# High and low inputs side by side in one 512-column matmul

## The edit

Where the input has 256 tokens, `side_by_side` takes the place of `project`: one matmul takes the high and the low half of an input tile, 512 columns in two stretches, against the high weights, and a second one of 256 columns the low weights against the high half. An output tile fills a bank: its left half holds high x high + low x high, its right half high x low. Whoever takes the sum adds both halves. `residual_sums` does so in two VectorE instructions a tile in the place of `residual_bank`; in the second block's feed-forward ScalarE copies the right half out, VectorE adds the left half, and one more VectorE instruction computes relu times the sum. Banks hand over one tile each instead of two.

```diff
+            def both(high, low):
+                return bass.AP(tensor=high.tensor, offset=high.offset,
+                               ap=[list(high.ap[0]), [low.offset - high.offset, 2], [1, S]])
+
+            def side_by_side(n, src, kt=KD, ready=None):
+                for i in range(n):
+                    wh, wl = grid(take(kt, 2 * P), kt, 2 * P)
+                    tiles = ([bank(), bank()],) if ready is not None and i == 0 else ([None], [None])
...
+                        for k in range(kt):
...
+                            high = src.high[:, k, 0:S]
+                            two = both(high, src.low[:, k, 0:S])
+                            for j, b in enumerate(group):
+                                m = j + n_group
+                                c = slice(P * m, P * m + P)
+                                out = b[:].rearrange("p (a n) -> p a n", a=2)
+                                if k == 0:
+                                    mm(out, wh[:, k, c], two, start=True, stop=False)
+                                    mm(b[:, 0:S], wl[:, k, c], high, start=False, stop=False)
+                                else:
+                                    mm(b[:, 0:S], wl[:, k, c], high, start=False, stop=False)
+                                    ins = mm(out, wh[:, k, c], two, start=False, stop=k == kt - 1)
...
-                project(3, ot)
+                side_by_side(3, ot)
...
-                            project(1, hidden(c, S), kt=tiles)
+                            side_by_side(1, hidden(c, S), kt=tiles)
                             spread(S, at=S)
-                            project(3, hidden(c, S), kt=tiles)
+                            side_by_side(3, hidden(c, S), kt=tiles)
...
-                            project(4, hidden(c, S), kt=tiles)
+                            side_by_side(4, hidden(c, S), kt=tiles)
...
+                if l:
+                    side_by_side(4, merged(T), ready=lambda k: base + k + 1)
...
+                            if l:
+                                side_by_side(1, at_pair, ready=ready)
...
+                            if l:
+                                side_by_side(1, hidden(c, T), kt=tiles)
...
+            def residual_sums(m, gate):
+                for k in m:
+                    b, free = bank()
+                    x = XC[:, k, 0:S]
+                    for j in range(2):
+                        half = b[:, S * j:S * j + S]
+                        if gate is None:
+                            ins = V.tensor_tensor(x, x, half, ALU.add)
+                        else:
+                            ins = V.scalar_tensor_tensor(x, half, MODC[:, gate + k, 0:1], x, ALU.mult, ALU.add)
+                        if j == 0:
+                            link(ins)
+                    ins.then_inc(free, 1)
+                    own(free)
...
 # ScalarE, second block's feed-forward, layer 1
+                                for j in range(2):
+                                    b, free = bank()
+                                    nc.scalar.activation(SM[:, st["sig"] % 2, S * j:S * j + S], b[:, S:2 * S],
+                                                         ACT.Copy).then_inc(relu_done, 1)
+                                st["sig"] += 1
+                                highs([hidden(c, T).tiles(m, m + 2)])
...
 # VectorE, the same place
+                                for j in range(2):
...
+                                    half = s[:, S * j:S * j + S]
+                                    V.tensor_tensor(half, half, b[:, 0:S], ALU.add).then_inc(free, 1)
+                                    own(free)
+                                V.scalar_tensor_tensor(TMP[:, i % 2, :], s, 0.0, s, ALU.max, ALU.mult)\
+                                    .then_inc(val_done, 1)
```

More of the change, by code:

```diff
@@ L558, in build @@
         gain_in = sem("gain_in")
-        res_done = sem("res_done")
         turned_out = sem("turned_out")
@@ L692, in arriving @@
                             ins.then_inc(acc_full, 1)
+            def both(high, low):
[5 more added lines that the diff above has]
+                    tiles = ([bank(), bank()],) if ready is not None and i == 0 else ([None], [None])
+                    for n_group, group in enumerate(tiles):
+                        if group[0] is None:
+                            group[0] = bank()
+                        for k in range(kt):
+                            if ready is not None and i == 0:
+                                need(ready(k))
+                            high = src.high[:, k, 0:S]
[10 more added lines that the diff above has]
+                                    ins = mm(out, wh[:, k, c], two, start=False, stop=k == kt - 1)
+                                    if k == kt - 1:
+                                        ins.then_inc(acc_full, 1)
+                    used()
             def groups_of(groups, ready):
@@ L947, in turn_out @@
                     if u == 3:
-                        pe.wait_ge(res_done, 1)
-                        if k == KD - 1:
-                            copied(g)
+                        copied(g + k - (KD - 1))
                     for t in range(NB):
@@ L1221, in _ @@
                 st["store"] += KD
-                project(4, merged(T), T, ready=lambda k: base + k + 1)
+                if l:
+                    side_by_side(4, merged(T), ready=lambda k: base + k + 1)
+                else:
+                    project(4, merged(T), T, ready=lambda k: base + k + 1)
                 mean_square(sq2 if T == 2 * S else sq1, KD, T)
@@ L1236, in _ @@
                         for m in range(tiles // 2):
-                            project(1, at_pair, T, ready=ready)
+                            if l:
+                                side_by_side(1, at_pair, ready=ready)
+                            else:
+                                project(1, at_pair, T, ready=ready)
                             ready = None
@@ L1249, in _ @@
                         for m in range(D // cols):
-                            project(1, hidden(c, T), T, m=cols // P, kt=tiles)
+                            if l:
+                                side_by_side(1, hidden(c, T), kt=tiles)
+                            else:
+                                project(1, hidden(c, T), T, m=cols // P, kt=tiles)
                             if m == 0:
@@ L1253, in _ @@
                             if last and m:
-                                turn_out(m - 1, st["acc"] - 2)
+                                turn_out(m - 1, st["acc"] - 3)
                         if last:
@@ L1395, in residual_squares @@
                 st["roots"] += 1
-                n = KD * T // BANK
+                n = 8
                 for u in range(units):
@@ L1412, in half_squares, with gained_highs @@
                     nc.scalar.activation(sq_half[s][:, k, :], XC[:, k, S * s:S * s + S], ACT.Square).then_inc(sq_done, 1)
-            def gained_highs(units, gain):
+            def gained_highs(units, gain, n=4):
                 nc.scalar.activation(SCRATCH[:, st["roots"] % 11:st["roots"] % 11 + 1], EPSC[:], ACT.Sqrt)
@@ L1420, in gained_highs @@
                         split()
-                    for i in range(4 * u // units, 4 * (u + 1) // units):
+                    for i in range(n * u // units, n * (u + 1) // units):
                         g = st["acc"] + i
                         act.wait_ge(acc_free[g % 4], g // 4 + 1)
-                        for k in (2 * i, 2 * i + 1):
+                        tiles = range(KD * i // n, KD * (i + 1) // n)
+                        for k in tiles:
                             st["store"] += 1
@@ L1427, in gained_highs @@
                                                  scale=VEC[:, gain + k:gain + k + 1]).then_inc(high_done, 1)
-                        for k in (2 * i, 2 * i + 1):
+                        for k in tiles:
                             nc.scalar.activation(sq1[:, k, :], XC[:, k, 0:S], ACT.Square).then_inc(sq_done, 1)
-                st["acc"] += 4
+                st["acc"] += n
             def root(nt, T, at=0, bias=EPSC):
@@ L1639, in _ @@
                 split()
-                first = st["res"]
-                residual(3)
+                first = 2 * st["res"]
+                residual(6)
                 split(3)
@@ L1687, in _ @@
                         else:
-                            gained_highs(4, vcol["l1_mix_norm"])
+                            gained_highs(4, vcol["l1_mix_norm"], n=8)
                     elif l and (kind, c) == ffn_turns[-2]:
@@ L1692, in _ @@
                         root(KD, S, at=S)
-                        st["acc"] += 4
+                        st["acc"] += 8
                         split(2)
@@ L1799, in _ @@
                                 steps += 1
-                            for n in banks(2, T):
+                            if l:
+                                for j in range(2):
[4 more added lines that the diff above has]
```

(42 more changed lines are left out.)

## The computation

```python
# block 1, layers 0 and 1
x = x + mixer(rms_norm(x, g))                  # ... ends in   o @ w_out          (1024 x 1024)
x = x + memory_cross_attention(...)
x = x + (silu(h @ w_gate) * (h @ w_up)) @ w_down                                 # 1024 -> 2816 -> 1024
# block 2, layer 1 (layer 0 works on 512 tokens: 256 and 256 of context)
h = h + g1 * merge_branches(..., w_o)                                            # 1024 x 1024
h = h + g2 * sq_relu_mlp(modulate(rms_norm_2(h), sh2, sc2), w_ff1, w_ff2)        # 1024 -> 4096 -> 1024
return rms_norm_2(h, final_g)
```

## Baseline

| what | value |
|---|---|
| median of three runs | 2088.24 us (2084.46 to 2094.93) |
| the profiled execution's own time | 2086.45 us |
| its span | 2084.7 us |
| TensorE matmuls busy | 2008.4 us, 96% of the span, 14920 matmuls |
| VectorE busy | 1139.6 us, 55% |
| ScalarE busy | 888.7 us, 43% |
| share of the chain that ended last | TensorE 86%, VectorE 5%, DMA 4%, ScalarE 3% |
| granted TensorE clock, mean | 0.982 |

### One profiled run, no edit

One profiled execution on the slowest core, in us unless ns is written; L12 is line 12 of the kernel. 1 busy time (PEld: TensorE's weight loads), 2 busy tenths in 40 slices (PEclk: granted clock), 3 DMA queues, 4 the chain that ended last, 5 costly groups with the idle time before them and its releaser, 6 DMA issues.

```text
span 2084.7 us, 35506 instructions
## 1 busy us (share of the span) xinstructions
PE 2008.4 (96%) x14920; PEld 1788.7 (86%) x14920; DVE 1139.6 (55%) x1987; ACT 888.7 (43%) x1498; POOL 165.2 (8%) x187
## 2 busy tenths in 40 slices
PE   7799999999999999999999999999999999999998
PEld 6759899998789999877688877777778887999998
DVE  6565565567556656524434445444444545666665
ACT  5464644444555445424522334222232435455443
POOL 0030000001103100002510000000000003000000
PEclk9899999999999999989999999999999999999999
DMA  7264599965746565413533325445444421664554
GB/s 229 74 206 153 141 220 221 214 186 153 222 152 191 175 190 163 127 53 119 160 93 107 96 81 163 161 142 166 157 142 158 153 74 31 182 195 146 183 182 132
DMA packets 331613, 317.71 MB, mean 152 GB/s; under 512 B 17061, under 2 KB 315820, under 8 KB 331198
## 3 DMA queue, kind: packets, MB, share of 16 engines
q1 hardware_dynamic: 324592, 298.89, 47.2%
q0 software_dynamic: 3904, 12.03, 3.1%
q10 hardware_dynamic: 2958, 4.52, 0.6%
HBM read 306.54 MB, written 8.85 MB: 151 GB/s over the span
## 4 chain that ended last, share of the span: by engine, by line
PE 86%; DVE 5%; DMA 4%; ACT 3%; issue 1%; POOL 0%; ACTq 0%; SPq 0%; DVEq 0%; POOLq 0%
PE acc L673 24%; PE acc L674 23%; PE acc L675 23%; DVE w_low L1900 3%; PE pss L838 2%; DMA raw<-in_l_w_down 1%; PE acc L688 1%; PE acc L689 1%; PE acc L690 1%; DMA raw<-in_w_mod 1%; PE pst L850 1%; ACT w_high L1368 1%; DMA raw<-in_l_w_up 1%; PE acc L865 1%; PE acc L821 1%
## 5 line engine op out<-in xcount | busy, mean ns | idle before, releaser
L1900 DVE TENSOR_TENSOR w_low<-raw,w_high 128x1024 fp32r<-128x1024 f32 (+4 forms) x503 | 560.9, 1155 | 178.0 <-ACT w_high L1368 177.2
L1368 ACT ACTIVATE w_high<-raw 128x1024 fp32r<-128x1024 f32 (+4 forms) x503 | 472.0, 984 | 399.9 <-PE acc L675 367.8
L673 PE MATMUL acc<-normed,w_high 128*128 128x256 f32 (+2 forms) x2008 | 637.7, 318 | 3.6 <-DVE w_low L1900 3.4
L674 PE MATMUL acc<-normed,w_high 128*128 128x256 f32 (+2 forms) x2008 | 631.9, 315 | 0.0
L675 PE MATMUL acc<-normed,w_low 128*128 128x256 f32 (+2 forms) x2008 | 631.8, 315 | 0.0
L673 PEld LDWEIGHTS acc<-normed,w_high 128*128 128x128 f32 (+1 forms) x2008 | 385.5, 192 | 32.8 <-DVE w_low L1900 5.2
L674 PEld LDWEIGHTS acc<-normed,w_high 128*128 128x128 f32 (+1 forms) x2008 | 385.7, 192 | 22.0
L675 PEld LDWEIGHTS acc<-normed,w_low 128*128 128x128 f32 (+1 forms) x2008 | 385.3, 192 | 22.5
L673 PE MATMUL acc<-inner,w_high 128*128 128x256 f32 (+2 forms) x1264 | 394.7, 312 | 4.0 <-DVE inner L1913 2.4
L674 PE MATMUL acc<-inner,w_high 128*128 128x256 f32 (+2 forms) x1264 | 391.8, 310 | 0.0
L675 PE MATMUL acc<-inner,w_low 128*128 128x256 f32 (+2 forms) x1264 | 391.4, 310 | 0.0
(11 more groups left out here) (255 smaller groups left out, 2123.7 us busy)
## 6 DMA issues: line engine op xcount, KB each, us to landing
raw<-in_w_ff SPq DMA_DIRECT2D x128, 512.0 KB, 4.4
raw<-in_w_mod SPq DMA_DIRECT2D x96, 512.0 KB, 5.0
raw<-in_w_in SPq DMA_DIRECT2D x84, 512.0 KB, 4.1
raw<-in_l_w_gate SPq DMA_DIRECT2D x44, 512.0 KB, 5.4
raw<-in_l_w_up SPq DMA_DIRECT2D x44, 512.0 KB, 4.6
raw<-in_l_w_down SPq DMA_DIRECT2D x32, 512.0 KB, 4.7
raw<-in_l_w_qkv SPq DMA_DIRECT2D x24, 512.0 KB, 4.6
raw<-in_l_w_out SPq DMA_DIRECT2D x16, 512.0 KB, 4.6
```

The lines of the kernel that those rows point to most:

```text
L673: mm(dst, lh, rh, start=i == 0, stop=False)
L674: mm(dst, lh, rl, start=False, stop=False)
L1368: nc.scalar.activation(WH[:, s % NSPLIT, w0:w0 + nw], RAW[:, r:r + nw], ACT.Copy)\
L1900: V.tensor_tensor(WL[:, s % NSPLIT, c], RAW[:, r:r + nw], WH[:, s % NSPLIT, c].bitcast(F32), ALU.subtract).then_inc(w_low, 1)
```

## Measured

The edit hardly moved the run time (-0.21%).

The changed kernel takes 2083.4 us (median of 14 executions; the kernel before beside it 2088.57 us, 14 executions). The ratio is 0.9979, with a 95% interval of 0.9969 to 0.9989: 4.4 us faster, 2.3 to 6.5 us. One of its executions took 2800.45 us at a mean granted clock of 0.65; it is left out of the ratio. Measured once more beside other executions of the kernel before it took 2083.41 us, ratio 0.9996 (0.9985 to 1.0007). So the gain lies between nothing and 6 us, within 0.5%, where 11 us were forecast. The two profiled executions have spans of 2084.7 and 2084.2 us; single executions of one kernel differ by more than that, so stages are compared here and not the spans.

The account below looks back on a forecast made before the run. The prediction took TensorE to set the pace where the change acts. Matmul savings of 13.6 us less 2.5 us given back made 11 us off 2088.2 us: 2077 us, range 2069 to 2087 us.

Parts of the forecast that it names:

- the matmul term: Output and down projections, last merge, layer 1's second-block feed-forward: 1024 triples become pairs, each 13.3 ns less, 13.6 us saved.
- a term put at nothing: After the down projections: additions are doubled, but the weight split beside them has room, so no cost was counted.
- the feed-forward term: First product of the second feed-forward: a longer chain to the weight split costs 2 to 3 us over 16 slots.
- One matmul fewer for the same columns saves time: Per weight tile with 256 tokens: 768 columns in two matmuls take 346.7 ns, for 360.0 ns in three.
- 13.3 ns for each of 1024 triples, 13.6 us: Groups of three matmuls per weight tile, where TensorE runs almost without a gap: each saves 13.3 ns, 13.6 us in all.
- The first feed-forward product gives back 2 to 3 us: Second feed-forward: the chain grows 0.35 us net, the slot shrinks to 5.55 us; 0.1 to 0.2 us lost in 16 slots.
- The additions after the down projections are doubled, but the split beside them has room: Down projections: VectorE's doubled additions would not make the weight split late; no cost was counted.
- The way to slower: All 64 slots: VectorE's separate half additions delay weight splits to 0.25 us over the old 5.76 us, 2104 us; slower 0.07.

## Looking back

### Why the prediction was wrong

The change gave 0.04 to 0.21% (2083.4 us both times, beside 2088.6 and 2084.3 us) where 2077 us, 11 us less, were forecast. The main cause: the wider matmuls give some 10 us, but VectorE's added work on the halves makes the weight splits late in two places, layer 1's last-but-one down turn in the first block and the first product of the second block's feed-forward, and TensorE loses 6.6 us there by its starts. With the right half left out of the sums in these two places alone, and every matmul kept, the kernel took 2076.3 us instead of 2083.4 us; with it left out of every sum it took 2076.5 us.

The forecast was 13.6 - 2.5 = 11.1 us. By the starts in the traces it is 10.3 us from the matmuls, less 3.2 us in the down turn and 3.4 us in the feed-forward product: 3.7 us. The measured time lies in the stated range of 2069 to 2087 us, but some 7 of the 11 us are not there: 3.3 us in the matmul term, 3.2 us in a term put at nothing, and 0.9 us in the feed-forward term.

- **One matmul fewer for the same columns saves time: right.** 360.0 ns for three 256-column matmuls became 349.9 ns for a pair. With three matmuls again and the changed sums, the kernel took 2094.1 us, 0.40% (0.25 to 0.55%) more than the kernel before. Against the two measurements of the changed kernel the matmul form is worth 9 to 13 us by the ratios.
- **13.3 ns for each of 1024 triples, 13.6 us: mis-sized, this step failed.** The sum took 226.7 ns from a stage of 512-column matmuls alone and 120.0 ns from one of 256 alone, and with them one cost beyond the columns (13.3 ns at 0.417 ns a column; the prediction has 13.4) for every matmul whatever its width. In the mixed sequence they take 233.9 and 116.0 ns, 20.5 and 9.3 ns beyond the columns: 10.1 ns saved a triple, 10.3 us. The input's two stretches aren't the reason: with the 512 columns read from one stretch a pair took 349.4 ns too. What is the reason stays open. The Trainium skill, "VectorE: DVE Perf Modes", section "The TRN2 errata", gives a matmul as 6 cycles beyond one a column at 2.4 GHz, which an estimate from these figures puts at 2.5 ns. The trace does not agree for these fp32r matmuls, whose widths 256 and 512, each among its like, leave 13.3 ns beyond the columns.
- **The first feed-forward product gives back 2 to 3 us: nearly right.** The chain from a full bank to the end of the split grew from 5.38 us (1901.72 to 1907.10) to 5.67 us (1914.05 to 1919.72), by 0.29 us where 0.35 us was estimated. TensorE waits after every second slot, with two weight buffers, and starts 0.32 us late, and 0.11 us of restart comes with each: eight times 0.43 us, 3.4 us.
- **"The additions after the down projections are doubled, but the split beside them has room": this step failed, a term put at nothing.** The columns are doubled, but four additions of 256 columns take 1.78 us where one of 512 took 0.69 us, 2.6 times. And one of the turns had no room: in layer 1's last-but-one down turn VectorE also prepares the next block's context input. From 802 to 828 us its busy time rose from 19.5 to 23.1 us, and TensorE's waits at the passage to the next turn cost 3.5 us where they cost 0.3. The prediction gave no row for this room; the only VectorE slot that it read is one of the other feed-forward. The busy time of each down turn, stretch by stretch, would have shown this one.
- **The way to slower, late splits in all 64 slots and 2104 us: it did not come so far,** but it was the right mechanism, at two places instead of everywhere.

The sum of 3.7 us by stages lies inside the first interval (2.3 to 6.5 us) and above the second (-1.5 to 3.1 us); the rest is within the spread of the two measurements.

Two additions of 256 columns cost VectorE more than one of 512. The Trainium skill, "VectorE: DVE Perf Modes", section "The TRN2 errata", says that a large tile pays a fixed latency once and many small ones each time, and that an fp32 addition of N columns takes (N + 151) / 0.96 ns. The trace agrees: 0.69 us for 512 columns and 0.42 us for 256, here with one of the two operands in PSUM.

### What to carry to other kernels

When a change saves on the engine that sets the pace and pays on another, look for the stage in which the other one has least to spare, not for its average: VectorE was at 55% over the span, but it was busy for 19.5 of 26 us where it mattered, with waits for ScalarE in the 6.5 us left. Splitting one instruction in two costs more than the same columns (0.42 us twice against 0.69 us): count instructions. And take the cost of a mixed sequence from a mixed sequence where the trace has one; two uniform ones gave 3.2 ns too little a pair here.

### What the runs showed of the hardware

A 512-column matmul in the mixed sequence took 233.9 ns from start to start, 7 ns more than among its like, and a 256-column one 116.0 ns, 4 ns less. It did not matter whether the 512 columns lay in one stretch or in two 16 KB apart: a pair took 349.4 ns either way. After a wait of even 0.15 us TensorE's first distance from start to start is 0.34 instead of 0.23 us.
